# Causal mask of the diagonal score tiles: 24 contraction rows and 32-column identity products in place of 128-column ones

## What was changed

The Q and K tiles get another layout of their rows below the 64 head rows: 32 rows for the selection (zero in K for the window), 8 rows for ALiBi, and 24 new rows. Query row j of the new ones is non-zero only for the 4 queries of run j within a tile of 128, with a value that depends on the place in the run; the key rows hold values such that the product is hugely negative for every key behind the query. 24 rows cover 96 of a diagonal tile's 128 queries; the last 32 queries still get their mask by an identity product, now of 32 columns. The new rows must act in the diagonal tile alone, so that tile has a product of its own with 128 rows, and the rest of the piece one with 104 rows. The selection is now evicted once from PSUM to a tile `selT`, and VectorE copies it into Q for each head after that head's last window step. Zeroing of Q rows by GpSimd goes away; one load for the new rows of Q is added, and the loads of the K rows of the window grow from 32 to 64 rows.

```diff
     E = NEG * (key[None, :] // 64 == np.arange(32)[:, None]).astype(np.float32)
-    c["kaug_s"] = np.concatenate([alk, np.zeros((24, T), np.float32), E], 0)
-    c["kaug_w"] = np.concatenate([alk, np.zeros((24, T), np.float32)], 0)
+    run, within = (tt % 128) // 4, (tt % 128) % 4
+    j = np.arange(24)[:, None]
+    c["qup"] = np.where(run == j, -np.exp2(55.0 - 38.0 * within), 0.0)
+    upk = np.where(run > j, np.exp2(72.0), np.where((run == j) & (within > 0), np.exp2(38.0 * within - 80.0), 0.0))
+    c["kaug_s"] = np.concatenate([E, alk, upk], 0)
+    c["kaug_w"] = np.concatenate([np.zeros((32, T), np.float32), alk, upk], 0)
...
+SELS = {}
+for _seg in range(16):
+    for _s in SEGS[_seg]:
+        if _s.kind == "w" and _s.last:
+            _at = max(_s.n + 2, JOB["n", _s.G, 0].n + 1)
...
+            SELS.setdefault(_at, []).append(_s)
...
     def read_out(j):
-                "V": (s_v, j.i + 1), "z": (s_zs, j.i + 1), "n": (s_nq, 4 * j.i + 4), "o": (s_oT, j.i + 1),
+                "V": (s_v, j.i + 1), "z": (s_zs, j.i + 1), "n": (s_nt, j.i + 1), "o": (s_oT, j.i + 1),
...
     def pe_scores(s):
-            K, rows = (KSs[s.g % 2], 128) if s.kind == "s" else (KWs[s.g % 2], 96)
+            K = KSs[s.g % 2] if s.kind == "s" else KWs[s.g % 2]
             for p in s.pieces:
+                k0, lo = p.kt * 128, s.kind == "w" and 0 <= p.r + 4 <= 3
+                c0, c1, t0, t1 = p.off, p.off + 128 * (p.hi - p.lo + 1), q0 + 128 * p.lo, q0 + 128 * (p.hi + 1)
                 up = p.r >= 0
-                lo = s.kind == "w" and 0 <= p.r + 4 <= 3
-                c1 = p.off + 128 * (p.hi - p.lo + 1)
-                mm = tensor.matmul(bank[:, p.off:c1], K[0:rows, p.kt * 128:(p.kt + 1) * 128],
-                                   Q[0:rows, s.hl, q0 + 128 * p.lo:q0 + 128 * (p.hi + 1)], start=True, stop=not (up or lo))
+                d = 128 if up else 0
+                if t1 > t0 + d:
+                    mm = tensor.matmul(bank[:, c0 + d:c1], K[0:104, k0:k0 + 128], Q[0:104, s.hl, t0 + d:t1], start=True, stop=not lo)
                 if up:
-                    mm = tensor.matmul(bank[:, p.off:p.off + 128], ident[:, :], tri[:, 0, :], start=False, stop=True)
+                    tensor.matmul(bank[:, c0:c0 + 128], K[:, k0:k0 + 128], Q[:, s.hl, t0:t0 + 128], start=True, stop=False)
+                    mm = tensor.matmul(bank[:, c0 + 96:c0 + 128], ident[:, :], tri[:, 128:160], start=False, stop=True)
                 if lo:
-                    mm = tensor.matmul(bank[:, c1 - 128:c1], ident[:, :], tri[:, 1, :], start=False, stop=True)
+                    mm = tensor.matmul(bank[:, c1 - 128:c1], ident[:, :], tri[:, 0:128], start=False, stop=True)
...
         elif j.kind == "n":
-            for hl in range(4):
-                vector.tensor_copy(Q[96:128, hl, tcols(j.a % 4)], psbf(j.slot)[0:32, 0:512]).then_inc(s_nq, 1)
+            if j.a:
+                vector.wait_ge(s_nq, 4 * j.a)
+            vector.tensor_copy(selT[:, :], psbf(j.slot)[0:32, 0:512]).then_inc(s_nt, 1)
...
+    def dve_selection(w):
+        vector.wait_ge(s_nt, w.G + 1)
+        vector.wait_ge(s_pv, w.n + 1)
+        vector.tensor_copy(Q[64:96, w.hl, tcols(w.tg)], selT[:, :]).then_inc(s_nq, 1)
...
     def dve_attention():
+            for w in SELS.get(n, ()):
+                dve_selection(w)
...
-        gpsimd.memset(Q[64:96, 0:2, :], 0.0).then_inc(s_zero, 1)
-        gpsimd.memset(Q[64:96, 2:4, :], 0.0).then_inc(s_zero, 1)
...
         sp_qaug(0)
+        sync.dma_start(out=Q[104:128, :, :], in_=dr["qup"].unsqueeze(1).to_broadcast([24, 4, T])).then_inc(l_up, 16)
         for i in range(2):
-            sync.dma_start(out=KWs[i][64:96, :], in_=dr["kaug_w"]).then_inc(l_aug, 16)
+            sync.dma_start(out=KWs[i][64:128, :], in_=dr["kaug_w"]).then_inc(l_aug, 16)
             sync.dma_start(out=KSs[i][64:128, :], in_=dr["kaug_s"]).then_inc(l_aug, 16)
```

More of the change, by code:

```diff
@@ L38, in _consts @@
     t = np.arange(128)[None, :]
-    c["tri"] = np.stack([np.where(k <= t, 0.0, NEG), np.where(k > t, 0.0, NEG)], 1).astype(np.float32)
+    c["tri"] = np.concatenate([np.where(k > t, 0.0, NEG), np.where(k <= t, 0.0, NEG)[:, 96:]], 1).astype(np.float32)
     tt = np.arange(T)
@@ L50, in _consts @@
     row = np.arange(32)[:, None]
-    kc = np.stack([np.concatenate([alc, np.zeros((24, NCMP)), NEG * (blk == 32 * tg - 1 + row)], 0) for tg in range(4)], 1)
-    c["kaug_c"] = np.tile(kc[:, :, None, :], (1, 1, NG, 1)).reshape(64, 4, NG * NCMP).astype(np.float32)
+    kc = np.stack([np.concatenate([NEG * (blk == 32 * tg - 1 + row), alc], 0) for tg in range(4)], 1)
+    c["kaug_c"] = np.tile(kc[:, :, None, :], (1, 1, NG, 1)).reshape(40, 4, NG * NCMP).astype(np.float32)
     newest = (tt - 31) // 16
@@ L79, in _consts @@
     return {n: np.ascontiguousarray(a).astype(ml_dtypes.bfloat16) for n, a in c.items()}
-_CONST_SHAPES = {"ident": [128, 128], "tri": [128, 2, 128], "kaug_s": [64, T], "kaug_w": [32, T],
-                 "kaug_c": [64, 4, NG * NCMP], "stair": [32, T], "qal": [8, NH, T], "vcc": [NCMP, NG, 33],
+_CONST_SHAPES = {"ident": [128, 128], "tri": [128, 160], "qup": [24, T], "kaug_s": [64, T], "kaug_w": [64, T],
+                 "kaug_c": [40, 4, NG * NCMP], "stair": [32, T], "qal": [8, NH, T], "vcc": [NCMP, NG, 33],
                  "fimp": [128, 16, 32]}
@@ L216 @@
             TAPS.setdefault(min(_j.n + 1 + _k, JOB["b", _j.a, _j.b].n), []).append((_j, _k))
+SELS = {}
[3 more added lines that the diff above has]
+            _at = max(_s.n + 2, JOB["n", _s.G, 0].n + 1)
+            assert _at < [q.n for q in SEGS[_seg] if q.kind == "s" and q.hl == _s.hl][0]
+            SELS.setdefault(_at, []).append(_s)
 TAIL = [(half, cp, 2 * half + i, 2 * cp + e) for half in range(2) for cp in range(4) for i in range(2) for e in range(2)]
@@ L256, in build_nc @@
     KSs = [ar("KS%d" % i, [128, T], BF16) for i in range(2)]
-    KWs = [ar("KW%d" % i, [96, T], BF16) for i in range(2)]
+    KWs = [ar("KW%d" % i, [128, T], BF16) for i in range(2)]
     at_Q = place["at"]
@@ L268, in build_nc @@
     at_M1 = place["at"]
-    tri = ar("tri", [128, 2, 128], BF16)
+    tri = ar("tri", [128, 160], BF16)
     gates = ar("gates", [128, 16, 48], F32)
@@ L286, in build_nc @@
     rsc = ar("rsc", [128, 8], F32)
+    selT = ar("selT", [32, 512], BF16)
     at_M1_end = place["at"]
@@ L348, in build_nc @@
     sem = nc.alloc_semaphore
-    l_id, l_cst, l_kcvc, l_aug, l_cw1, l_gn, l_nw, l_fnw = [sem("ld_" + n) for n in ("ident", "cst", "kcvc", "kaug", "w1", "wgn", "nw", "fnw")]
+    l_id, l_cst, l_kcvc, l_aug, l_cw1, l_gn, l_nw, l_fnw, l_up = [
+        sem("ld_" + n) for n in ("ident", "cst", "kcvc", "kaug", "w1", "wgn", "nw", "fnw", "qup")]
     l_x = [sem("ld_x%d" % i) for i in range(NX)]
@@ L361, in build_nc @@
     t_out = [sem("st_out%d" % i) for i in range(2)]
-    s_zero, s_cw = sem("zero_rows"), sem("conv_w_half")
+    s_ones, s_cw = sem("V_ones"), sem("conv_w_half")
     s_ms, s_rt, s_rs, s_xn, s_xT, s_hTe, s_hTo = [sem(n) for n in ("meansq", "rms", "rrms", "xn", "xT", "hT_even", "hT_odd")]
@@ L366, in build_nc @@
     s_kce, s_kco, s_q, s_k, s_v = [sem(n) for n in ("kcvc_even", "kcvc_odd", "Q", "KSKW", "V2")]
-    s_zt, s_zs, s_nq, s_oT = [sem(n) for n in ("z_tanh", "zsil", "Qsel", "obT")]
+    s_zt, s_zs, s_nt, s_nq, s_oT = [sem(n) for n in ("z_tanh", "zsil", "selT", "Qsel", "obT")]
     s_has, s_u, s_y0, s_y1, s_y2, s_st, s_sz, s_yb, s_oa = [sem(n) for n in ("has", "u", "y_tap2", "y_tap1", "y_tap0", "sz_tanh", "sz", "y_gate", "out_a")]
@@ L549, in pe_scores @@
             m = 32 * s.tg + 31
-            mm = tensor.matmul(bank[0:m, :], KC[:, s.tg, s.g * NCMP:s.g * NCMP + m], Q[:, s.hl, q0:q0 + 512], start=True, stop=True)
+            mm = tensor.matmul(bank[0:m, :], KC[0:104, s.tg, s.g * NCMP:s.g * NCMP + m], Q[0:104, s.hl, q0:q0 + 512], start=True, stop=True)
         else:
@@ L594, in pe_attention @@
         tensor.wait_ge(l_aug, 16 * 4)
-        tensor.wait_ge(s_zero, 4)
+        tensor.wait_ge(s_ones, 2)
+        tensor.wait_ge(l_up, 16)
         tensor.wait_ge(s_pbe, 2)
@@ L1045, in pool_front @@
             load_wa(i)
-        gpsimd.memset(Q[64:96, 0:2, :], 0.0).then_inc(s_zero, 1)
-        gpsimd.memset(Q[64:96, 2:4, :], 0.0).then_inc(s_zero, 1)
-        for i, V2 in enumerate(V2s):
-            gpsimd.wait_ge(s_zero, 2 + i)
-            gpsimd.memset(V2[:, :, :, 64:65], 1.0).then_inc(s_zero, 1)
+        for V2 in V2s:
+            gpsimd.memset(V2[:, :, :, 64:65], 1.0).then_inc(s_ones, 1)
         gpsimd.wait_ge(s_xn, 8)
@@ L1057, in pool_front @@
         load_conv(0)
-        gpsimd.wait_ge(s_zero, 4)
     def pool_combine(G):
@@ L1125, in sp_qaug @@
             sync.wait_ge(s_S, SEG_END[G - 4])
-        sync.dma_start(out=Q[96:128, :, tcols(s)], in_=dr["stair"][:, tcols(s)].unsqueeze(1).to_broadcast([32, 4, 512])).then_inc(l_q[s], 16)
-        sync.dma_start(out=Q[64:72, :, tcols(s)], in_=dr["qal"][:, 4 * (G // 4):4 * (G // 4) + 4, tcols(s)]).then_inc(l_q[s], 16)
```

(10 more changed lines are left out.)

## The computation

```python
# selected branch: 8 blocks of 64 keys for each query (by importance), keys up to the query
s_s = einsum(q, ks) - slopes * d_s                 # d = query position - key position (ALiBi)
p_s = masked_softmax(s_s, s_ok & (d_s >= 0))
# window branch: the last 512 keys
s_w = einsum(q, kw) - slopes * d_w
p_w = masked_softmax(s_w, (d_w >= 0) & (d_w < WINDOW))
# compressed branch: softmax over 127 pooled keys; its probabilities also choose the 8 blocks
o = sum(gate * o_branch)                           # over the three branches
```

## The kernel as it stood

| | |
|---|---|
| median of 3 runs | 1156.53 us (1156.47 to 1156.68) |
| the profiled execution's own time | 1155.73 us |
| its span (slowest core) | 1154.7 us |
| spans of the cores | 1151.8 to 1154.7 us |
| TensorE busy | 1092.0 us, 95% |
| ScalarE busy | 682.6 us, 59% |
| VectorE busy | 558.3 us, 48% |
| GpSimd busy | 285.3 us, 25% |
| TensorE's share of the chain that ended last | 89% |
| granted TensorE clock, cores | 0.994 to 0.996 |

### Its profile

How to read it: one execution, slowest core, us unless ns; L and a number is a source line. 1 busy time by engine, 2 the same in 40 slices (tenths; PEclk the granted TensorE clock), 3 DMA queues, 4 the chain that set the end, 5 groups by cost and what they waited for, 6 DMA issues and landing times.

```text
span 1154.7 us, 28214 instructions; the slowest of 8 cores (1151.8 to 1154.7 us)
## 1 busy us (share of the span) xinstructions
PE 1092.0 (95%) x9705; PEld 645.4 (56%) x9864; DVE 558.3 (48%) x1204; ACT 682.6 (59%) x1309; POOL 285.3 (25%) x335
## 2 busy tenths in 40 slices
PE   3898999999999999999999999999999999999997
PEld 1465666665666665666666565666564444444443
DVE  2745554544456454555554457555543232633236
ACT  3962677777766777767787776677772111321113
POOL 3200154150351513065325026360507000000000
PEclk9999999999999999999999999999999999999999
DMA  9961300003110200132020006302305942730006
GB/s 225 240 102 20 62 6 22 15 17 60 40 35 26 43 21 7 39 55 47 21 51 13 11 21 109 72 12 56 97 25 143 192 77 74 263 102 1 1 1 219
DMA packets 39350, 76.18 MB, mean 66 GB/s; under 512 B 4781, under 2 KB 24109, under 8 KB 38957
## 3 DMA queue, kind: packets, MB, share of 16 engines
q0 software_dynamic: 10224, 27.41, 14.7%
q1 hardware_dynamic: 28989, 46.95, 12.7%
HBM read 84.98 MB, written 16.78 MB: 88 GB/s over the span
## 4 chain that ended last, share of the span: by engine, by line
PE 89%; issue 3%; DVE 3%; ACT 2%; DMA 2%; SPq 1%; DVEq 0%; ACTq 0%
PE psb L663 19%; PE psb L478 19%; PE psb L560 14%; PE psb L586 9%; PE psb L431 8%; PE psb L452 5%; PE psb L636 5%; PE psb L440 2%; PE psb L563 2%; DMA s_xt<-x 2%; PE psb L550 1%; PE psb L580 1%; ACT s_Pb L768 1%; PE psb L565 1%; PE psb L533 1%
## 5 line engine op out<-in xcount | busy, mean ns | idle before, releaser
L768 ACT ACTIVATE s_Pb<-psb 128x512 bf16<-128x512 f32 (+1 forms) x864 | 462.5, 578 | 195.6 <-PE psb L563 106.9
L586 PEld LDWEIGHTS psb<-s_V,s_Pb 128*128 128x128 bf16 x3296 | 195.7, 98 | 130.2 <-issue 21.9
L478 PE MATMUL psb<-s_hT,s_wc 128*128 128x512 bf16 x983 | 255.1, 379 | 3.2
L586 PE MATMUL psb<-s_V,s_Pb 128*128 128x65 bf16 x3296 | 241.1, 193 | 11.4 <-ACT s_Pb L768 6.0
L560 PE MATMUL psb<-s_Q,s_KS 128*128 128x512 bf16 (+3 forms) x579 | 185.9, 344 | 0.0
L1067 POOL TENSOR_TENSOR s_prod<-s_O_st,s_coef 128x768 f32<-128x768 f32 x64 | 97.0, 1516 | 328.9 <-DVE s_coef L952 328.9
L478 PEld LDWEIGHTS psb<-s_hT,s_wc 128*128 128x128 bf16 x1024 | 95.2, 98 | 85.1 <-issue 1.8
L431 PE MATMUL psb<-s_hT,s_wa 128*128 128x512 bf16 x481 | 122.6, 386 | 9.4 <-DVE s_hT L879 7.4
L663 PE MATMUL psb<-s_hT,s_wt 128*128 128x512 bf16 x501 | 121.0, 382 | 2.8 <-DVE s_O_st L941 2.2
L560 PE MATMUL psb<-s_Q,s_KW 96*128 96x512 bf16 x448 | 118.4, 302 | 0.2 <-issue 0.2
L563 PE MATMUL psb<-s_tri,s_ident 128*128 128x128 bf16 x512 | 104.0, 220 | 2.2 <-DVE s_Q L839 1.9
(11 more groups left out here) (122 smaller groups left out, 1396.8 us busy)
## 6 DMA issues: line engine op xcount, KB each, us to landing
s_xt<-x SPq DMA_DIRECT2D x16, 512.0 KB, 19.3
s_wc<-w_conv POOLq DMA_DIRECT2D x32, 256.0 KB, 8.2
s_wt<-w_tail POOLq DMA_DIRECT2D x16, 512.0 KB, 19.3
s_xr<-x SPq DMA_DIRECT2D x16, 512.0 KB, 5.9
out<-s_os SPq DMA_DIRECT2D x16, 512.0 KB, 3.6
s_wa<-w_att POOLq DMA_DIRECT2D x14, 512.0 KB, 7.1
scr_a<-s_oas SPq DMA_DIRECT2D x32, 128.0 KB, 1.8
scr_b<-s_obs SPq DMA_DIRECT2D x16, 256.0 KB, 2.1
```

Source lines behind the costliest of these rows:

```text
L478: mm = tensor.matmul(bank[:, :], wc[s][:, k, :], hT[:, k, tcols(j.b)], start=(k == 0), stop=(k == 7))
L586: mm = tensor.matmul(acc[:, i * 65:(i + 1) * 65], P[:, at:at + 128], V2s[s.g % 2][:, p.kt, vb, :], start=(s.first and p.off == 0 and i == ...
L768: scalar.activation(P[:, 0:s.width], bank[:, 0:s.width], AF.Exp).then_inc(s_exp, 1)
```

## Forecast, written ahead of the run

TensorE was taken to set the pace of the attention steps from 117 to 868 us. The terms summed as -17 + 1.5 - 1.5 + 3 = -14 us, giving 1142.5 us, range 1138 to 1149.

## Measured

About level: a run takes 0.4% less time than it did.

| | before | after |
|---|---|---|
| runs | 1155.6 to 1156.7 us, median 1156.5 | 1150.3 to 1153.3 us, median 1152.0 |
| ratio, 95% interval | | 0.996 (0.9947 to 0.9974) |
| the profiled execution's own time | 1155.73 us | 1150.32 us |
| its span (slowest core) | 1154.7 us | 1149.2 us |
| spans of the cores | 1151.8 to 1154.7 us | 1144.3 to 1149.2 us |

The kernel got 4.4 us faster; 14 were forecast. The last three rows are worked out from the starts in the traces of all eight cores: attention gained 6.6 us before rounding, and the part ahead of it lost 1.6. ("The tail" starts with the first product after the attention.)

The account below looks back on a forecast made before the run.

Parts of the forecast that it names:

- The main step: Diagonal tiles' 512 identity products: removing 96 of 128 columns each saves TensorE time, 512 x (57 - 24) = 17 us.
- The extra load in the front hides under work: Ahead of the attention: the extra load hides under work before 117 us, with no time set for it.
- The selection releases the ring earlier, 1.5 us gained: Selection read from PSUM once, not four times, then copied from SBUF: bank ring released earlier, a guessed 1.5 us gained.
- 64 extra copies for VectorE: Selection copies: VectorE, busy 76 of 150 us, takes 64 extra small copies; no time set for them.
- Rows of the contraction cost nothing: Score products on TensorE: contracting 104 or 128 rows should make no difference in time.
- 24 ns were set for the narrow product: Diagonal tiles' identity product of 32 columns: 24 ns estimated from gate products of 48 columns every 25 ns.
- The split was given 1.5 us: Diagonal tile's own score product: 384 more products and weight loads at 4 ns each, 1.5 us added.
- the strongest rival, exposed weight loads and 1178 us: Split score products: each added weight load exposed whole, 0.1 us each, 38 us against 17 saved; chance of slower 0.04.
- The 3 us that ScalarE was to take back: Short attention steps: ScalarE's exponential ends them, so a shorter TensorE step waits longer; 3 us of the saving given back.

## Afterwards

### Why the prediction was wrong

The forecast was 14 us, from 1156.5 to 1142.5 us; measured were 4.4, to 1152.0 us. The main step was right: the identity products are TensorE time on the path that sets the end. With their width alone changed, 32 columns in place of 128 (the mask of the other 96 queries left out, the ALiBi slopes halved), the old kernel took 1142.9 us, 13.3 us less by the ratio to the old one's runs beside it. The main cause of the small result is that the rest of the change, which was to cost nothing, gave back 9.1 of these 13.3 us, in three parts.

1. "The extra load in the front hides under work": wrong, the largest part. The new rows of Q and the larger loads of the window's K rows land while TensorE runs its last products ahead of the attention. There TensorE stood still for up to 1.9 us on a core, and its granted clock over the next 10 us was 0.83 instead of 1.00 on the slowest core. With these loads issued after the first score product the pause was gone, and the changed kernel took 1147.9 us instead of 1152.0: 4.1 us. So a transfer can cost although no instruction waits for it. The profile names no semaphore for the pause. The packet times point to TensorE's own instructions: on all 13 cores with such a pause it goes on 1.4 to 1.8 us after a 16 KB packet of an instruction queue has ended, and that packet ended at 77.0 to 79.0 us, where it ended at 73.9 to 77.4 us before the change. That this packet is the cause is inferred, not shown by a run of its own.

2. "The selection releases the ring earlier, 1.5 us gained": wrong in sign. The way over an SBUF tile puts a second copy between the selection and the first step that needs it. In the segments with three steps per window unit that copy comes too late, and TensorE waits 0.9 us in each of two of them. With the selection made two dense jobs earlier in such segments, on top of the later loads, the kernel fell from 1147.9 to 1145.2 us: 2.7 us. Some 2 us of it are the two waits; the rest are shorter waits behind the diagonal tiles, whose cause stays open. No gain from an earlier release shows in the waits. (The forecast also counted 64 extra copies for VectorE; there are 16, since 64 from PSUM became 16 from PSUM and 64 from SBUF.) The changed kernel on its slowest core, VectorE, GpSimd and TensorE in turn, in one such segment:

```profile
310.70 1.66 DVE L882 COPY s_Q<-s_selT 32x512 bf16<-32x512 bf16 x3
...
309.80 1.47 POOL L1093 TENSOR_TENSOR s_prod<-s_O_st,s_coef 128x768 f32<-128x768 f32 x1
311.48 0.73 POOL L1098 TENSOR_TENSOR s_o<-s_prod 128x256 f32<-128x256 f32 x1 [0.20 <-POOL s_prod L1093]
...
311.57 0.32 PE L579 MATMUL psb<-s_Q,s_KS 104*128 104x384 bf16 x1 [0.88 <-DVE s_Q L882]
```

The three copies take 1.66 us, where three undisturbed ones would take 3 x 0.28 = 0.84. GpSimd runs an operation at their start, which ends at 311.27 us; the first copy takes 0.72 us and ends at 311.42, and TensorE's first selected product waits for it. So some 0.44 of the 0.88 us are the slower copy, and the rest is that it starts late.

3. "Rows of the contraction cost nothing": wrong, though not because fewer rows are slow. What costs is a change of the number of rows from one product to the next, 3 to 4 ns each time. In the old kernel with nothing changed but the split, a product of 96 rows and 128 columns took 55.0 ns behind another one with 96 rows and 58.8 behind one with 128; one with 128 rows took 58.5 behind 96 and 55.9 behind 128. Of the old kernel's score products only the window's had fewer than 128 rows; in the changed one all but the diagonal tiles' have 104, between neighbours with 128. With 128 rows in all of the two branches the attention stretch fell from 742.2 to 739.0 us: 3.1 us (rounded from 742.15 and 739.03). The old trace had it: 0.22 us for 512 columns was read there for a window product with 96 rows, and the same width with 128 rows was never set beside it (220 against 216 ns).

The three make 4.1 + 2.7 + 3.1 = 9.9 us, against the 9.1 between the narrow product alone and the whole change (the first two are differences of the kernels' times, the third one of the attention stretch). They were not all taken away in one kernel; the largest combination measured, late loads with the earlier selection, is 2.3 us above the narrow product alone, about the price of the rows.

The smaller terms: 24 ns were set for the narrow product, 26 to 28 were measured, 1 to 2 us in all. The Trainium skill ("TensorE: Matmul & The Clock Gate", section "Back-to-back issue gap") gives about 25 ns as the floor for 1 to 64 columns; the trace agrees within 3 ns. The split was given 1.5 us; alone it cost nothing (ratio 1.0001, 0.9991 to 1.0011), and so the strongest rival, exposed weight loads and 1178 us, is refuted. In the whole change the split also puts products of 104 and 128 rows side by side, which is a share of part 3. The 3 us that ScalarE was to take back were about right: with the narrow product alone TensorE's waits for ScalarE's exponentials grew from 6.0 to 8.1 us on the slowest cores.

### What to carry to other kernels

Price first what a change adds beside the work that it removes: here the removed columns were worth 13.3 us as forecast, and a load, a copy and a mix of contraction rows took 9 of them. A load in a stretch where TensorE runs without slack isn't free just because its consumer comes later; look at how busy the DMA engines are there, and issue it where they idle. Where products follow each other closely, give neighbours the same number of contraction rows, or price each change (3 to 4 ns here). Put a copy on the way of a mask or an index only where the trace shows the first reader some microseconds later in every segment, the shortest ones included.

### What the runs showed of the hardware

- A product took 3 to 4 ns longer, from its start to the next one's, when the product before it had another number of contraction rows. With 128 columns: 96 rows 55.0 ns behind 96 and 58.8 behind 128; 128 rows 58.5 behind 96 and 55.9 behind 128. With 104 rows in the changed kernel: 128 rows and 512 columns 219.1 ns behind 104 and 215.1 behind 128.
- VectorE's copy from SBUF to SBUF (32x512, bf16) took 0.28 us alone and up to 1.55 us when it started while GpSimd ran; the copy from PSUM took 0.41 us with or without GpSimd. In these lines of the changed kernel the copy ends 0.15 us after GpSimd's operation:

```profile
314.10 1.55 DVE L882 COPY s_Q<-s_selT 32x512 bf16<-32x512 bf16 x1
...
314.03 1.47 POOL L1093 TENSOR_TENSOR s_prod<-s_O_st,s_coef 128x768 f32<-128x768 f32 x1
```

The Trainium skill ("SBUF — State Buffer", section "Who interferes with whom") says that a VectorE copy in a two-port mode and a GpSimd operation take a shared port pair in turn, and that the later one waits for the earlier one's end; the trace agrees, with 0.15 us between the two ends in each of the copies of over 0.6 us. In which mode the copy ran, no run shows.
- After a pause of TensorE inside a row of gate products the granted clock over 80 to 90 us was lower on some cores: in the changed kernel 0.83, 0.83 and 0.66 after pauses of 0.8, 1.1 and 1.9 us, but 1.00 after 0.5 and 1.6 us; with 128 rows in every score product 0.66 or 0.83 on all eight cores, after pauses of 1.1 to 3.8 us.
- The pause ended 1.4 to 1.8 us after the end of a 16 KB packet on queue q8 ("instruction"), on 13 of 13 cores.
